# Weighing all blocks of an attention pair in one run, and the second half of the last query tile ahead of the first unit

## The edit

`weigh_pair` takes all key blocks of its pair in one call, at the end of the even unit. The odd units have no weighing. The second half of the last query tile's projection, `project(11, 1)`, stands ahead of unit 0 and no longer between units 0 and 1, and its high and low parts are read out one unit earlier on ScalarE and VectorE.

```diff
-            def weigh_pair(e, blocks):
+            def weigh_pair(e):
...
-                elif blocks[0] == 0:
+                else:
                     pe.wait_ge(o_sq, e - 1)
                     pe.wait_ge(o_lo, e - 1)
-                for i in blocks:
+                for i in range(len(kbs)):
                     turned(2 * e + 1, i)
                     for kv in range(KV):
                         n, rows = 2 * e + kv, slice(kv * HD, (kv + 1) * HD)
                         last = pe.matmul(ps[rows, 6 + e % 2, :], vz[b][:, kbs[i], rows], pT[n % 4 // 2][:, n % 2, i, :],
                                          start=i == 0, stop=i == len(kbs) - 1)
-                if blocks[-1] == len(kbs) - 1:
-                    last.then_inc(pv_done, 1)
+                last.then_inc(pv_done, 1)
...
             project(11, 0)
             four_square_sums()
+            project(11, 1)
 
             for n in range(UNITS):
-                if n == 1:
-                    project(11, 1)
...
-                if n >= 2:
-                    blocks = range(len(key_blocks(PAIRS[n // 2 - 1][0])))
-                    weigh_pair(n // 2 - 1, blocks[-1:] if n % 2 else blocks[:-1])
-            weigh_pair(UNITS // 2 - 1, range(2))
+                if n >= 2 and n % 2 == 0:
+                    weigh_pair(n // 2 - 1)
+            weigh_pair(UNITS // 2 - 1)
...
-                    if n == 1 and j == 1:
+                    if n == 0 and j == 1:
                         proj_low(11)
...
             for n in range(UNITS):
-                if n == 1:
+                if n == 0:
                     proj_high(11)
```

## The program it belongs to

```python
# windowed_gqa, one block of 128 queries: q (8 heads x 64), k and v (2 kv heads x 64)
logits = jnp.einsum('bqkgd,bjkd->bkgqj', q_blk, k_blk) * scale + bias
logits = jnp.where(valid, logits, -jnp.inf)          # |q - k| <= 128, so 2 or 3 key blocks
m = jnp.maximum(jnp.max(logits, axis=-1), sink_f)
p = jnp.exp(logits - m[..., None])
denom = jnp.sum(p, axis=-1) + jnp.exp(sink_f - m)
out = jnp.einsum('bkgqj,bjkd->bqkgd', p / denom[..., None], v_blk)
# then mix = concat(rmsnorm(attn), rmsnorm(four)) @ w_o, layer norm, conv FFN, layer norm
```

## Baseline

| what | value |
| --- | --- |
| median time | 962.35 us |
| the profiled execution's own time | 963.37 us |
| its span | 961.6 us |
| PE busy in the span | 944.0 us (98%) |
| DVE busy in the span | 786.2 us (82%) |
| PE, DVE, ACT, POOL busy in 180 to 185 us | 5.00, 4.80, 4.68, 4.65 us |
| PE, DVE, ACT, POOL busy in 185 to 190 us | 5.00, 4.97, 4.12, 4.63 us |
| second half of the last query tile on PE | 155.28 to 158.01 us |
| scores of units 9 and 11, first start | 182.44 and 191.15 us |
| granted TensorE clock in 145 to 230 us | 1.00 of full speed |

### Profiler output for the unedited kernel

One profiled execution on the slowest core, in us unless ns is written; L12 is line 12 of the kernel. 1 busy time (PEld: TensorE's weight loads), 2 busy tenths in 40 slices (PEclk: granted clock), 3 DMA queues, 4 the chain that ended last, 5 costly groups with the idle time before them and its releaser, 6 DMA issues.

```text
span 961.6 us, 12084 instructions
## 1 busy us (share of the span) xinstructions
PE 944.0 (98%) x4402; PEld 773.6 (80%) x4402; DVE 786.2 (82%) x1147; ACT 471.7 (49%) x706; POOL 282.2 (29%) x257
## 2 busy tenths in 40 slices
PE   7999999999999999999999999999999999999996
PEld 6888887667888788888888888888888888888885
DVE  5666488987886899889798888898888699977798
ACT  5575467868014664554455445445545754333200
POOL 2300327993940000010010001100000199990032
PEclk9999999999999999999999999999999999999999
DMA  8245153928031136365555464654527886564212
GB/s 312 83 87 175 22 132 136 304 45 305 10 144 43 67 91 160 79 164 132 121 142 134 100 172 100 142 148 105 153 66 262 339 340 232 190 229 171 96 66 109
DMA packets 110811, 142.06 MB, mean 148 GB/s; under 512 B 21164, under 2 KB 72320, under 8 KB 110753
## 3 DMA queue, kind: packets, MB, share of 16 engines
q1 hardware_dynamic: 104352, 129.69, 40.6%
q0 software_dynamic: 5184, 9.44, 7.2%
q10 hardware_dynamic: 1216, 2.17, 0.7%
HBM read 112.18 MB, written 47.97 MB: 167 GB/s over the span
## 4 chain that ended last, share of the span: by engine, by line
PE 93%; DVE 4%; issue 2%; DMA 1%; ACT 0%; POOL 0%; SPq 0%; DVEq 0%
PE ps L792 28%; PE ps L794 28%; PE ps L793 28%; PE ps L1042 2%; PE ps L1021 2%; DVE bn L1301 1%; DVE acc L1862 1%; PE ps L998 1%; PE ps L1154 1%; PE ps L999 1%; DMA acc<-in_x_prompt 1%; PE ps L827 1%; DVE pT L1518 0%; DVE prob L1510 0%; DVE mv L1305 0%
## 5 line engine op out<-in xcount | busy, mean ns | idle before, releaser
L792 PE MATMUL ps<-db_hi,ga_hi 128*128 128x512 f32 x252 | 98.0, 389 | 0.0
L793 PE MATMUL ps<-db_lo,ga_hi 128*128 128x512 f32 x252 | 98.0, 389 | 0.0
L794 PE MATMUL ps<-db_hi,ga_lo 128*128 128x512 f32 x252 | 98.0, 389 | 0.0
L792 PE MATMUL ps<-x1h,wa_hi 128*128 128x512 f32 x192 | 75.6, 394 | 0.0
L794 PE MATMUL ps<-x1h,w_lo 128*128 128x512 f32 x192 | 74.8, 389 | 0.0
L2220 ACT ACTIVATE hc<-U,taps 128x512 f32<-128x512 f32 x60 | 48.7, 813 | 53.1 <-DVE U L1697 41.5
L793 PE MATMUL ps<-x1l,wa_hi 128*128 128x512 f32 x192 | 74.7, 389 | 0.0
L737 POOL TENSOR_TENSOR acc<-acc,gain_bc 128x1024 f32<-128x1024 f32 x12 | 40.5, 3374 | 84.6 <-ACT bias_bc L1912 84.6
L2225 ACT ACTIVATE hc<-hc 128x512 f32<-128x512 f32 x44 | 27.9, 633 | 71.3 <-DVE hc L1714 71.3
L1912 ACT ACTIVATE ga_hi<-ga_raw 128x1536 fp32r<-128x1536 f32 x21 | 31.3, 1490 | 62.0 <-DMA db_raw<-in_w_down 28.8
L1298 DVE TENSOR_TENSOR ga_lo<-ga_raw,ga_hi 128x1536 fp32r<-128x1536 f32 x21 | 48.5, 2310 | 9.9 <-ACT ga_hi L1912 9.9
(11 more groups left out here) (314 smaller groups left out, 2892.5 us busy)
## 6 DMA issues: line engine op xcount, KB each, us to landing
w_raw<-in_w_up SPq DMA_DIRECT2D x44, 512.0 KB, 4.9
ga_raw<-gs_scratch SPq DMA_DIRECT2D x21, 768.0 KB, 4.6
ts_scratch<-in_w_down SPq DMA_DIRECT2D x12, 768.0 KB, 14.9
gs_scratch<-gsum SPq DMA_DIRECT2D x9, 1024.0 KB, 4.5
db_raw<-ts_scratch SPq DMA_DIRECT2D x12, 768.0 KB, 6.2
db_raw<-in_w_down SPq DMA_DIRECT2D x9, 768.0 KB, 6.5
ts_scratch<-in_w_down POOLq DMA_DIRECT2D x18, 256.0 KB, 5.1
gs_scratch<-gated SPq DMA_DIRECT2D x9, 512.0 KB
```

Of the source, the lines that this page charges most:

```text
L792: pe.matmul(out, whi, xhi, start=start, stop=False, skip_group_check=onto)
L793: pe.matmul(out, whi, xlo, start=False, stop=False, skip_group_check=onto)
L794: return pe.matmul(out, wlo, xhi, start=False, stop=stop, skip_group_check=onto)
```

## Expected

TensorE (PE) and VectorE were both taken as busy nearly without a gap. Pairs +2.9 us, less returns at units 13 and 15, net +1.6; projection +0.7; sum +2.3 us, forecast 964.6 us, range 962.0 to 966.4.

## Timing with the edit

The kernel with the change takes 967.87 us (median of 6 runs, 967.22 to 970.98) against 963.0 us (962.32 to 964.48) for the kernel before in the same comparison. The predicted direction was right; the time lies above the range of 962.0 to 966.4 us, and the change cost more than twice the forecast 2.3 us.

The account below looks back on a forecast made before the run.

Parts of the forecast that it names:

- The predicted direction: Whole kernel: slower, by 2.3 us; chances slower by over 0.2% 0.52, within 0.2% 0.36, faster by over 0.2% 0.12.
- the longer run in unit 4: End of unit 4: the prediction gave no term; it counted 0.86 us for four more matmuls only in later pairs.
- 1.35 us given back from unit 13 on: Units 13 and 15: output products serve as cover, so 1.1 us and a changeover of 0.25 us come back.
- 0.7 us for the moved projection: Ahead of unit 0: first scores 2.73 us later, VectorE idle absorbs 1.8, unit 3 returns 0.2; net +0.7 us.
- The four pairs between units 5 and 13: Odd units 5, 7, 9, 11: PE waits for VectorE's copy; about 0.6 us per pair, 0.86 in 5 and 11; 2.9 together.
- No recovery behind attention: Behind attention: PE is full, so the whole sum of +2.3 us reaches the end.
- The other side: Attention: VectorE catches up, no new wait, seven 0.25 us changeovers and 1.7 us idle saved; about 959.5 us; faster chance 0.12.

## Looking back

### Why the prediction was right in direction and wrong in size

The kernel got slower by 5.2 us (ratio 1.0054, 1.0039 to 1.0069) where 2.3 us were forecast. Attention runs in 16 units, an even and the odd one behind it making a pair; "the stretch" is the time in one trace from the square sums ahead of unit 0 to the first transpose of x1 behind attention (124.60 us before, 130.27 after). The main cause is the merged weighing, all matmuls of a pair in one run at the end of the even unit: alone it costs 3.6 us (966.57 us, ratio 1.0037). It takes about 1.1 us of matmuls out of every odd unit, where they covered VectorE's low part, its part of w_o and its first copy, and puts 0.86 us into the even unit, where TensorE is already the slower engine (VectorE waits for its scores for 1.10 and 1.15 us behind units 8 and 10 before the change, 1.83 and 2.02 after). TensorE then waits 1.96, 0.87, 1.10 and 1.63 us for that copy ahead of units 6, 8, 10 and 12 (0.76 and 0.49 us before, in two of these places). The second cause is the move of the projection, alone 2.1 us (964.69 us, ratio 1.0022). The two alone add to 5.7 us, against 5.2 for both.

The steps that failed are three terms of the sum: the longer run in unit 4, put at nothing (0.92 us); 1.35 us given back from unit 13 on (0.58 came); and 0.7 us for the moved projection (2.1 alone).

**The four pairs between units 5 and 13.** The prediction said that without the weighing in the odd unit TensorE waits for VectorE's copy, so the pair gets longer by about 0.6 us, or 0.86 where it waited before, 2.9 us for the four. Mechanism right and size close: the trace has 3.23 us. The mechanism is shown by experiments. With the same run placed at the end of the odd unit, and the projection where it was, the kernel took 963.58 us (ratio 1.0006) against 966.57 with it in the even unit, so it is the place and not the run that costs. Moving two parts of w_o of 0.74 us from ahead of the copy in odd units into idle time of even units took 1.35 us off the trace, at the same total work. Putting the copies ahead of this work inside the same unit did not help (969.6 us): the waits for the copies fell to 0.28 to 0.70 us, and waits for the PSUM banks of the scores and, behind unit 13, for w_o and the postponed low part took their place.

**What the merge does outside these pairs.** Here a term was missing. The prediction counted the longer run at the end of units 6, 8, 10 and 12, but left out that of unit 4, which costs the same: the rest of unit 4 took 0.92 us more. It also credited 1.35 us at units 13 and 15, 1.10 for unit 13 and a changeover at unit 15. Unit 13 gave its 1.10 us back. At unit 15 there was no changeover to save: in the kernel before, the four matmuls stood there directly ahead of the last weighing, one run of twelve (2.79 us), so they only moved into unit 14, and the last weighing, now a run of eight, waited 0.44 us for the copy of unit 15, which the four had covered. From the first to the third output product 0.52 us more was needed. So 0.6 us came back, and from unit 4 on the merge cost 3.59 us where 1.6 was said.

**The projection ahead of unit 0.** The prediction had VectorE as the limit: its chain starts 2.73 us later, 1.8 us of idle time absorb most of it, unit 2 comes 0.9 us late, unit 3 gives 0.2 back and 0.7 us remain. The first part was near: unit 2 came 1.22 us late (13.22 us after the square sums, 12.00 before). The step to unit 3 failed: it came 2.8 us late, since the wait that decides there is GpSimd's. In the kernel before GpSimd began to normalise unit 2 5.76 us after the square sums; with the move alone it waited 3.94 us for ScalarE's exponentials and began at 9.79. Their scores come behind the projection, ScalarE reads out its half of the last query tile first (1.20 us), and half of the scores wait for VectorE's read-out of it too (1.39 us). From there GpSimd ran without a gap, a unit in about 3.5 us and 1.65 us for the reciprocal roots between units 2 and 3, so that unit 3 was released at 18.36 us instead of 15.57. The stretch grew by 2.84 us, and with the roots moved behind the last unit by 1.23 us (963.66 us, ratio 1.0004). The prediction left GpSimd out of this sum, and with it the roots, which cost nothing before because 1.20 us of idle time stood behind them.

**No recovery behind attention.** Right: from the first transpose of x1 to the end both traces take the same to 0.1 us.

**The other side.** The case for a faster kernel was that VectorE catches up, so that no new wait appears, seven changeovers of 0.25 us are saved and 1.7 us of old idle time goes. (These terms add to 958.9 us, not to the 959.5 that was given, and only six of the groups stood apart.) VectorE did not catch up, but part of it is real: a run of eight takes 1.94 us against twice 1.08, so 0.22 us is saved for each merged run, and by distances between starts 0.24 (unit 13 got 1.10 us shorter, four more in a run cost 0.86). The Trainium skill ("TensorEngine Tiling (Array Packing)", Key Properties) says that changing the tiling mode drains the engine; the weighing is the one stage that writes 64 rows at a time, and the 0.22 us for each separate group agrees with that, though no run here separates the drain from other costs of a change of group.

**What stays open.** The trace differences, one trace for each kernel, are not the timed ones: 5.67 us against 5.2 for the whole change, 2.84 against 2.1 for the move, 3.59 against 3.6 for the merge from unit 4 on. And the two causes do not quite add in the traces: with both, the transposes of unit 4 start 2.08 us late, with the move alone 2.80. From the transposes of unit 3 to those of unit 4 it is 3.08 us with both and 3.77 with the move alone, since the run of four is gone from unit 3. How the last 1.2 us of the move divide between GpSimd and the engines ahead of it no run shows.

### What to carry to other kernels

When two engines alternate and each unit of one feeds the other through one or three buffers, the work must match unit by unit, not only in sum: before merging small pieces of work into one run, list for each unit what the slower partner does during the piece that is taken away, since that piece may be the cover of a copy. Follow a delay at the head of a pipeline through every engine of the chain: the one with the least slack over the next units, here GpSimd, fixes the loss, even if its own work is unchanged. And count the moved cost in every unit in which it lands, the first and the last too.

### What the runs showed of the hardware

- The granted TensorE clock fell from 1.00 to 0.50, that is from 2.4 to 1.2 GHz, for 3.4 us in four of the six executions of the experiments, and not in those of the kernels before and after. In the three whole microseconds ahead of the one in which it fell TensorE was busy for 0.45 to 0.65 of the time on average, with no single idle longer than 1.06 us. But the four that kept 1.00 had microseconds as little busy at the same place (0.49 before, 0.44 after), and the kernel before had the same idles as the merged weighing alone (0.85, 0.15 and 0.73 us). So these rows do not tell the executions that fell from those that did not. The stretch of low clock cost the merged weighing alone 1.60 us by the end of its first weighing; with the move alone it cost nothing, since GpSimd held TensorE back anyway (unit 3 at 18.36 us, and at 18.33 with the whole change, which had none). The Trainium skill ("TensorE: Matmul & The Clock Gate", Part 1) has two levels of this clock, 1.2 and 2.4 GHz, and the 0.50 and 1.00 seen here agree with that. It says too that how a kernel meets them varies from run to run; here two kernels with the same idles met them differently, in one execution each.
- An interruption costs TensorE more than the idle that the profile lists. With VectorE's copies put ahead of its low part and w_o, in the whole change, the eight waits around units 6, 8, 10 and 12 list 4.01 us against 5.56 for the four of the change as it was, 1.55 less, but the first output product came only 0.5 us earlier: four interruptions more, about 0.25 us each (an estimate from these numbers).
- GpSimd takes 1.02 us for a power over 128x4 elements and 1.65 over 128x8, beside 0.20 us for a multiplication over 128x4.
